# A hybrid decoder step: the scan's small products set between main ones, its taps made sooner and loaded behind the first swap

## The chip, the cores and the metric

The kernel runs on one NeuronCore of a Trainium2 chip. The metric is device time in microseconds for one execution. Engines named below: PE (TensorE, matrix products; its weight loads are listed apart as PEld), DVE (VectorE), ACT (ScalarE), POOL (GpSimd, here only an issuer of transfers) and SP (SyncE, the other issuer). Each engine takes its instructions in the order of the program; between engines stand semaphores.

## The reference

One layer of a decoder trunk on 576 tokens (512 of a new sequence, 8 x 8 of sequences that go on). One input projection feeds a diagonal complex state space (64 groups of 16 channels, 64 complex states each) and a gated short convolution; both are gated, projected, merged, projected again and normalised.

```
proj = jnp.einsum('bld,dn->bln', x, w_in)
u_a, z_a, b_c, c_c, h_c, z_c, g_a, g_c = jnp.split(proj, SPLIT_POINTS, axis=-1)
# state space, per group: h_l = lam * h_(l-1) + B_bar u_l
y = jnp.einsum('blgp,gcp->blgc', h_re, c_re) - jnp.einsum('blgp,gcp->blgc', h_im, c_im)
y = jax.nn.gelu(y.reshape(bt, L, D_SSM) + d * uf)
y = y * jax.nn.sigmoid(y @ w_glu)
y_a = (y * jax.nn.silu(z_a)) @ w_out_a
y_c = (b_c * conv3(c_c * h_c) * jax.nn.silu(z_c)) @ w_out_c
out = (jax.nn.sigmoid(g_a) * y_a + jax.nn.sigmoid(g_c) * y_c) @ w_o
y = layer_norm(DN_ALPHA * x + out)
```

## The kernel before

All matrix products are split: a weight `w_raw` is rounded by ACT to `w_hi` (fp32r), DVE makes the rest `w_lo = w_raw - w_hi`, and each product is the sum of three (`w_hi` with `xh`, `w_hi` with `xl`, `w_lo` with `xh`). The unit of the program is a **half**: 8 slices of 128 rows of one weight block, for each slice three pairs of main products (a pair is the two token halves of 288 columns, into the two banks of `acc`), 48 products in all (L596 to L609). The halves are numbered through: 0 to 15 make `u`, 16 to 79 the convolution, 80 to 95 `z_a`, 96 to 159 the gates, then come the GLU, the two output projections and the last one. The weights have three slots; at step h of its own loop ACT and DVE split the weight of half h + 2, when half h - 1 has left its slot.

Beside the halves 16 to 159 runs the scan of the state space, eight blocks of 8 groups, one every 16 halves. `ssm_step(h, off)` says which block has its step `off` at half h; `off` counts from the block's first half, 16 + 16 b. Engines look at it in their own loops, each after its work for the half. Where a half is odd, the evacuation of `acc` on ACT at that step waits for the end of the half, so that what follows it in ACT's order runs at the start of the next half. A block's steps:

- POOL loads the block's matrices (`load_mats`), DVE makes `mb` (input), `lc` and `bbar` (output) from them; POOL loads `u_raw`.
- ACT and DVE split `lc`, `mb` and `u_raw` into `lch`/`lcl`, `lbh`/`lbl` and `uh`/`ul`.
- PE `states_in` (L618): 24 products of 128 weight columns with 72 columns each into `v_ps`, and behind them in the same function the **taps**: 8 products of 32 weight columns (`bbar`) with 128 columns of `lc`, in fp32, each into its own quarter of `y_ps`' partitions.
- ACT takes `v_ps` to `v_st` and the taps to `k_st`. The taps are split into `k_hi` and `k_lo`, stored to `k_dram` (`store_k`) and loaded back, shifted, as `lth` and `ltl` in 16 transfers (`load_lt`).
- `v_st` and `v_sw` (its two halves of partitions swapped by two transfers, `swap`) are turned by DVE and scanned (`scan`, ends with `s_ready`), swapped a second time and turned back (`turn_back`) into `st`, which shares `u_raw`. From it ACT and DVE make `hh` and `hl`.
- PE `outputs` (L638): 48 products with 72 columns into `y_ps`. ACT takes them to `y_pre`; a GELU on DVE and ACT; POOL stores `y_pre` to `y_dram` (`store_y`).

`states_in` stands whole in front of half 7 of the block, `outputs` whole in front of half 19. When all blocks are done, SP loads `y_dram` back, one slice in each of 8 halves from `Y_LOAD` on; ACT and DVE split them into `yh` and `yl`. PE waits for all 8 `yl` in front of half 160, the GLU. `ones` (L687) is a full-width fp32 product in the last projection.

Of the kernel before, what the change touches and what calls it, by code (L numbers as in the profile page):

```python
# [60 lines left out]
Y_LOAD = SSM0 + SSM_PER * (BLK - 1) + 23  # L61
# [31 lines left out]
def build(nc, d):  # L93
# [275 lines left out]
    def _(sp):  # L369
# [32 lines left out]

        for h in range(H_U, H_CONV):
            load_half(h + 4)
            if h % 4 >= 2:
                s, n = h % 2, h // 4 * 2 + h % 2
                sp.wait_ge(u_evac, n + 1)
                sp.dma_start(u_dram[n], u_stage[s][:, :]).then_inc(u_stored[s], 16)
        for h in range(H_CONV, H_GLU):
# [11 lines left out]
            if Y_LOAD <= h < Y_LOAD + NB:  # L421
                n = h - Y_LOAD
                if n == 0:
                    sp.wait_ge(y_made, BLK)
                    sp.wait_ge(y_stored, U_LOAD * (BLK - 1))
                if n == NB - 1:
                    sp.wait_ge(y_stored, U_LOAD * BLK)
                if n >= 2:
                    sp.wait_ge(yl_ready, n - 1)
                sp.dma_start(y_in[n % 2][:, :], y_dram[n]).then_inc(y_loaded[n % 2], 16)  # L430
# [77 lines left out]
    def _(pool):  # L508
# [40 lines left out]
        def load_lt(b):  # L549
            pool.wait_ge(k_stored, 32 * (b + 1))  # L550
            if b == 0:
# [13 lines left out]
        def scan_moves(h):  # L565
            if (b := ssm_step(h, -1)) is not None:
                load_mats(b)
            if (b := ssm_step(h, 2)) is not None:
# [7 lines left out]
            if (b := ssm_step(h, 11)) is not None:  # L576
                store_k(b)
            if (b := ssm_step(h, 13)) is not None:
                load_lt(b)
            if (b := ssm_step(h, 24)) is not None:  # L580
                store_y(b)

        store_mq()
        for h in range(SSM0 - 1, SSM0 + SSM_PER * (BLK - 1) + 25):
# [3 lines left out]
    def _(pe):  # L588
# [7 lines left out]
        def half(h, par, mh_, ml_, k0, first, last, per_block=None, ts=(0, 1)):  # L596
            pe.wait_ge(lo_ready, h + 1)
            s = h % NW
            for k in range(KH):
# [18 lines left out]
        def states_in(b):  # L618

            pe.wait_ge(lbl_ready, b + 1)  # L620
            pe.wait_ge(ul_ready, b + 1)
            if b:
                pe.wait_ge(v_evac, b)
            for g in range(NG):
                ins = pe.matmul(out_of(v_ps, g), lbh[:, g, :], uh[:, g, :], start=True, stop=False)  # L625
                ins = pe.matmul(out_of(v_ps, g), lbh[:, g, :], ul[:, g, :], start=False, stop=False)  # L626
                ins = pe.matmul(out_of(v_ps, g), lbl[:, g, :], uh[:, g, :], start=False, stop=True)  # L627
            ins.then_inc(v_done, 1)
            pe.wait_ge(lc_ready, b + 1)
            if b:  # L630
                pe.wait_ge(y_evac, b)
            for g in range(NG):
                x, q = divmod(g, 4)
                ins = pe.matmul(y_ps[32 * q:32 * q + 32, 0, x * P:(x + 1) * P], bbar[:, g, :],
                                lc[:, g, 0:T, :].rearrange("p t c -> p (t c)"), start=True, stop=True)
            ins.then_inc(k_done, 1)

        def outputs(b):  # L638
            pe.wait_ge(hl_ready, b + 1)
            pe.wait_ge(lcl_ready, b + 1)  # L640
            pe.wait_ge(lt_loaded, LT_LOAD * (b + 1))
            pe.wait_ge(k_evac, b + 1)
            for g in range(NG):
                o = out_of(y_ps, g)
                ch, cl = (t[:, g, :, :].rearrange("p t c -> p (t c)") for t in (lch, lcl))
# [880 lines left out]
```

## Time and profile before

| | |
|---|---|
| median of 3 runs | 1616.14 us (1606.73 to 1617.73) |
| the profiled execution | 1612.88 us, its span 1611.0 us |
| PE busy | 1574.2 us, 98% of the span |
| DVE, ACT, POOL busy | 821.0, 442.7, 188.7 us |
| mean granted clock of PE | 0.984 |
| chain that ended last | PE 93%, DVE 5% |

The profile page gives busy time by engine, the chain of work that ended last, and groups of instructions; the trace behind it gives rows in order of time. A matmul's start is its issue, its end is modelled and includes the way through the array, so that products that follow each other overlap in the rows; the distance from start to start is what counts. A granted clock of 1.00 is 2.4 GHz, 0.50 is 1.2 GHz, and values between are means over a stretch.

### The profile page before, as it was taken

Reading aid. Unit: us, or ns where it says so; the run is one execution under the profiler, and the core shown is the slowest. Engines: PE = TensorE matmul, PEld = TensorE weight load, DVE = VectorE, ACT = ScalarE, POOL = GpSimd, SP = SyncE. Lnnn points to the kernel's source line nnn. Section 1 sums busy time; section 2 is a strip of 40 time slices with the busy share of each in tenths; the row PEclk is TensorE's granted clock in tenths of the full one; section 3 lists DMA queues with packets and bytes.
Section 4 is the critical chain, followed back from the end, with each engine's and each line's share of the span. In section 5 each row is a group of like instructions: output and inputs, shape, how many; then the busy total and the mean of one; then the engine's idle time right before and its main releaser. Section 6 shows DMA issues by size and latency. Waiting matters only on the chain.

```text
span 1611.0 us, 27255 instructions
## 1 busy us (share of the span) xinstructions
PE 1574.2 (98%) x11852; PEld 1569.7 (97%) x11852; DVE 821.0 (51%) x1147; ACT 442.7 (27%) x565; POOL 188.7 (12%) x348
## 2 busy tenths in 40 slices
PE   8999999999999999999999999999999999999994
PEld 8999999999999999999999999999999999999994
DVE  5977274464463553543523523223743355566887
ACT  4222222222222122222222222222421122333444
POOL 0110041121211311212212212010000000000000
PEclk9999999999999999999999999999999999999997
DMA  8352362362453543634734625244544443455673
GB/s 306 104 154 85 99 169 78 115 145 66 138 118 99 141 113 116 167 108 120 176 89 135 155 82 162 82 146 151 178 148 131 130 129 116 150 190 192 183 224 106
DMA packets 87304, 221.23 MB, mean 137 GB/s; under 512 B 19728, under 2 KB 28432, under 8 KB 87184
## 3 DMA queue, kind: packets, MB, share of 16 engines
q1 hardware_dynamic: 71312, 188.78, 37.4%
q0 software_dynamic: 15872, 30.70, 8.8%
q8 instruction: 93, 1.52, 0.4%
q14 instruction: 27, 0.22, 0.0%
HBM read 186.55 MB, written 28.16 MB: 133 GB/s over the span
## 4 chain that ended last, share of the span: by engine, by line
PE 93%; DVE 5%; SPq 1%; issue 1%; DMA 0%; ACT 0%; DVEq 0%
PE acc L606 88%; DVE w_lo L926 1%; SPq L397 1%; PE y_ps L651 0%; PE y_ps L650 0%; PE y_ps L648 0%; PE y_ps L649 0%; DMA w_raw<-in_w 0%; PE y_ps L647 0%; DVE r_all L1410 0%; PE v_ps L627 0%; PE v_ps L626 0%; PE y_ps L646 0%; PE v_ps L625 0%; DVE r_all L1409 0%
## 5 line engine op out<-in xcount | busy, mean ns | idle before, releaser
L606 PE MATMUL acc<-xh,w_hi 128*128 128x288 f32 x2560 | 557.0, 299 | 10.2 <-DVE w_lo L926 10.2
L606 PE MATMUL acc<-xl,w_hi 128*128 128x288 f32 x2560 | 554.5, 298 | 0.0
L606 PE MATMUL acc<-xh,w_lo 128*128 128x288 f32 x2560 | 554.5, 298 | 0.0
L926 DVE TENSOR_TENSOR w_lo<-w_raw,w_hi 128x1024 fp32r<-128x1024 f32 x264 | 322.8, 1223 | 411.1 <-ACT w_hi L719 409.6
L719 ACT ACTIVATE w_hi<-w_raw 128x1024 fp32r<-128x1024 f32 x264 | 278.7, 1057 | 610.8 <-PE acc L606 594.1
L606 PEld LDWEIGHTS acc<-xh,w_hi 128*128 128x128 f32 x2560 | 416.5, 191 | 12.2 <-DVE w_lo L926 7.3
L606 PEld LDWEIGHTS acc<-xl,w_hi 128*128 128x128 f32 x2560 | 416.0, 191 | 0.0
L606 PEld LDWEIGHTS acc<-xh,w_lo 128*128 128x128 f32 x2560 | 415.9, 191 | 0.0
L606 PE MATMUL acc<-mh,w_hi 128*128 128x288 f32 x512 | 151.4, 296 | 0.0
L606 PE MATMUL acc<-mh,w_lo 128*128 128x288 f32 x512 | 150.7, 294 | 0.0
L606 PE MATMUL acc<-ml,w_hi 128*128 128x288 f32 x512 | 150.7, 294 | 0.0
L606 PEld LDWEIGHTS acc<-mh,w_hi 128*128 128x128 f32 x512 | 96.0, 188 | 0.2
L606 PEld LDWEIGHTS acc<-ml,w_hi 128*128 128x128 f32 x512 | 96.0, 188 | 0.2
L606 PEld LDWEIGHTS acc<-mh,w_lo 128*128 128x128 f32 x512 | 96.0, 187 | 0.0
L833 ACT ACTIVATE out_st<-acc 128x576 f32<-128x576 f32 x32 | 20.8, 651 | 205.1 <-PE acc L606 205.1
L563 POOL DMA_DIRECT2D y_dram<-y_pre x64 | 33.6, 531 | 295.3 <-DVE y_pre L1206 274.7
L606 PE MATMUL acc<-gcl,w_hi 128*128 128x288 f32 x256 | 55.0, 296 | 0.0
L606 PE MATMUL acc<-gch,w_lo 128*128 128x288 f32 x256 | 55.0, 296 | 0.0
L606 PE MATMUL acc<-gah,w_hi 128*128 128x288 f32 x256 | 55.0, 296 | 0.0
L606 PE MATMUL acc<-gal,w_hi 128*128 128x288 f32 x256 | 55.0, 296 | 0.0
L606 PE MATMUL acc<-gah,w_lo 128*128 128x288 f32 x256 | 55.0, 296 | 0.0
L606 PE MATMUL acc<-gch,w_hi 128*128 128x288 f32 x256 | 55.0, 296 | 0.0
(266 smaller groups left out, 1530.7 us busy)
## 6 DMA issues: line engine op xcount, KB each, us to landing
w_raw<-in_w SPq DMA_DIRECT2D x264, 512.0 KB, 3.8
sg_dram<-out_st SPq DMA_DIRECT2D x32, 288.0 KB, 4.5
v_sw<-v_st POOLq DMA_DIRECT2D x32, 144.0 KB, 4.9
gc_in<-sg_dram SPq DMA_DIRECT2D x16, 288.0 KB, 2.8
sz_in<-sg_dram SPq DMA_DIRECT2D x16, 288.0 KB, 2.8
x_in<-in_xT SPq DMA_DIRECT2D x32, 144.0 KB, 2.2
outT<-o_st SPq DMA_DIRECT2D x32, 144.0 KB, 1.8
mb<-mq_dram POOLq DMA_DIRECT2D x8, 512.0 KB, 8.4
```

The costliest lines, as they stand in the source:

```text
L397: sp.dma_start(k_dram[part, b, :, :, 0:KROW - T * GC].rearrange("x p n -> p x n"), zeros[:, :, :]).then_inc(zeros_stored, 16)
L563: pool.dma_start(dst[j], y_pre[GC * j:GC * j + GC, :, :]).then_inc(y_stored, 16)
L606: ins = pe.matmul(acc[:, par, t, 0:TH], w, m[:, k0 + k, t * TH:(t + 1) * TH], start=first and k == 0 and n == 0, stop=last and k == KH - 1 ...
L719: act.activation(w_hi[h % NW][:, :], w_raw[:, h % NW, :], ACT.Copy).then_inc(hi_ready, 1)
L833: act.activation(two(out_st[n % 4][:, :]), halves_of(acc[:, n % 2]), ACT.Sigmoid).then_inc(g_sig, 1)
L926: dve.tensor_tensor(w_lo[h % NW][:, :], w_raw[:, h % NW, :], w_hi[h % NW][:, :].bitcast(F32), ALU.subtract).then_inc(lo_ready, 1)
```

## The change

- On PE the small products no longer stand in a row. `half` takes a list `beside` and calls its functions after each pair of main products (24 times a half). `taps` is a function of its own: one tap after every third pair of half 7. `states_in` is set after every second pair of halves 9 and 10, 12 products in each; `outputs` after two of three pairs of halves 19, 20 and 21, 16 in each.
- The splits of the inputs move: `lch`, `lbh`, `uh` on ACT to step 7, `lbl` and `ul` on DVE to step 8, `lcl` to step 9. The taps are evacuated at step 8, split by steps 10 and 11 and stored at step 11; the states are evacuated at step 11, the sums and the first swap are at step 12, the scan at 13, `turn_back` at 15, `hh` at 16, `hl` as before at 17. The output's steps move by two or three halves.
- On POOL `load_lt` stands behind the first swap and ahead of the second, and waits for `v_done`, since `lth` and `ltl` lie over `lbh` and `lbl`. `load_u` moves by one step.
- `turn_table` on DVE waits for the block before's `st_ready`.
- At the end SP loads the `y` slices two at a time, from one half later on, and ACT and DVE split two in each of halves 154 to 157.

```diff
-Y_LOAD = SSM0 + SSM_PER * (BLK - 1) + 23
+Y_LOAD = SSM0 + SSM_PER * (BLK - 1) + 24
...
+            if h == Y_LOAD:
+                sp.wait_ge(y_made, BLK)
+                sp.wait_ge(y_stored, U_LOAD * (BLK - 1))
+                load_y(0)
+                load_y(1)
+            if Y_LOAD + 2 <= h < Y_LOAD + 5:
+                load_y(2 * (h - Y_LOAD) - 2)
+                load_y(2 * (h - Y_LOAD) - 1)
...
             pool.wait_ge(k_stored, 32 * (b + 1))
+            pool.wait_ge(v_done, b + 1)
...
-            if (b := ssm_step(h, 9)) is not None:
+            if (b := ssm_step(h, 11)) is not None:
+                store_k(b)
+            if (b := ssm_step(h, 12)) is not None:
                 pool.wait_ge(v_ready, b + 1)
                 swap(v_sw, v_st, v_swapped)
-            if (b := ssm_step(h, 12)) is not None:
+                load_lt(b)
+            if (b := ssm_step(h, 13)) is not None:
                 pool.wait_ge(s_ready, b + 1)
                 swap(v_sw, v_st, s_swapped)
...
+                    for emit, b, part in beside:
+                        emit(b, part, 3 * k + n)
...
+        def states_in(b, part, at):
+
+            if part == 0 and at == 0:
+                pe.wait_ge(lbl_ready, b + 1)
+                pe.wait_ge(ul_ready, b + 1)
+                if b:
+                    pe.wait_ge(v_evac, b)
+            if at % 2:
+                return
+            g, m = divmod(12 * part + at // 2, 3)
...
+        def taps(b, part, at):
+
+            if at == 0:
+                pe.wait_ge(lc_ready, b + 1)
+                if b:
+                    pe.wait_ge(y_evac, b)
+            if at % 3:
+                return
+            g = at // 3
...
+            if at % 3 == 2:
+                return
+            g, m = divmod(16 * part + at // 3 * 2 + at % 3, 6)
...
-            if (b := ssm_step(h, 7)) is not None:
-                states_in(b)
-            if (b := ssm_step(h, 19)) is not None:
-                outputs(b)
+            beside = [(emit, b, part) for emit, off, part in ((states_in, 9, 0), (states_in, 10, 1), (taps, 7, 0),
+                                                              (outputs, 19, 0), (outputs, 20, 1), (outputs, 21, 2))
+                      if (b := ssm_step(h, off)) is not None]
...
-            if (b := ssm_step(h, 3)) is not None:
+            if (b := ssm_step(h, 7)) is not None:
                 act.wait_ge(lc_ready, b + 1)
...
-            if (b := ssm_step(h, 4)) is not None:
                 act.wait_ge(lb_ready, b + 1)
...
+            if (b := ssm_step(h, 8)) is not None:
+                dve.wait_ge(lbh_ready, b + 1)
+                dve.tensor_tensor(lbl[:, :, :], mb[:, :, :, :].rearrange("p g c s -> p (g c s)"),
+                                  lbh[:, :, :].bitcast(F32), ALU.subtract).then_inc(lbl_ready, 1)
+                dve.wait_ge(uh_ready, b + 1)
+                dve.tensor_tensor(flat(ul), flat(u_raw), flat(uh).bitcast(F32), ALU.subtract).then_inc(ul_ready, 1)
```

How rows on PE move, at the taps of the first block. Before, behind the states' products and ahead of half 7 (a row is a line of the kernel, the operation, what is written from what, and columns; L606 are main products, L634 the taps):

```order
L627 MATMUL v_ps<-uh,lbl 128x72
L625 MATMUL v_ps<-uh,lbh 128x72
L626 MATMUL v_ps<-ul,lbh 128x72
L627 MATMUL v_ps<-uh,lbl 128x72
L634 MATMUL y_ps<-lc,bbar 32x128 x8
L606 MATMUL acc<-xh,w_hi 128x288 x2
L606 MATMUL acc<-xl,w_hi 128x288 x2
```

In the changed kernel, inside half 7 (L611 are the main products, L650 the taps):

```order
L611 MATMUL acc<-xh,w_hi 128x288 x2
L650 MATMUL y_ps<-lc,bbar 32x128
L611 MATMUL acc<-xl,w_hi 128x288 x2
L611 MATMUL acc<-xh,w_lo 128x288 x2
L611 MATMUL acc<-xh,w_hi 128x288 x2
L650 MATMUL y_ps<-lc,bbar 32x128
L611 MATMUL acc<-xl,w_hi 128x288 x2
L611 MATMUL acc<-xh,w_lo 128x288 x2
```

The eight taps, which followed each other, now have six main products between one and the next.

On DVE, around the inputs of the states of the second block. Before, in steps 5 and 6 (L926 is the split of a weight, L1183 and L1186 make `lbl` and `ul`):

```order
L926 TENSOR_TENSOR w_lo<-w_raw,w_hi 128x1024
L1291 TENSOR_TENSOR conv_t_91<-conv_t_91,acc 128x576
L1183 TENSOR_TENSOR lbl<-mb,lbh 128x1024
L1186 TENSOR_TENSOR ul<-u_raw,uh 128x576
L926 TENSOR_TENSOR w_lo<-w_raw,w_hi 128x1024
L1206 TENSOR_TENSOR y_pre<-y_pre,scr 128x576
```

In the changed kernel, in steps 6 to 9 (L943 is the split of a weight, L1197 and L1200 make `lbl` and `ul`):

```order
L943 TENSOR_TENSOR w_lo<-w_raw,w_hi 128x1024 x2
L1318 TENSOR_TENSOR gate_t<-gate_t,acc 128x576
L1320 TENSOR_TENSOR conv_t_91<-conv_t_91,gate_t 128x576
L1223 SCALAR_TENSOR_TENSOR scr_78<-y_pre 128x576
L1224 SCALAR_TENSOR_TENSOR scr_78<-scr_78,y_pre 128x576
L943 TENSOR_TENSOR w_lo<-w_raw,w_hi 128x1024
L1197 TENSOR_TENSOR lbl<-mb,lbh 128x1024
L1200 TENSOR_TENSOR ul<-u_raw,uh 128x576
L943 TENSOR_TENSOR w_lo<-w_raw,w_hi 128x1024
```

`lbl` and `ul` stand three halves later in DVE's order, behind the end of half 7 and the split of half 10's weight; the first product that reads them stands two halves later than before.

On ACT, in the same steps of the changed kernel (L735 rounds a weight, L826 is the evacuation at the end of half 7):

```order
L735 ACTIVATE w_hi<-w_raw 128x1024
L826 ACTIVATE gate_t<-acc 128x576
L757 ACTIVATE lch<-lc 128x1024
L760 ACTIVATE lbh<-mb 128x1024
L763 ACTIVATE uh<-u_raw 128x576
L735 ACTIVATE w_hi<-w_raw 128x1024
L773 ACTIVATE k_st<-y_ps 128x256
```

The three roundings, which stood in two steps of their own, now stand between that evacuation and the rounding of half 10's weight.

## Rows read from the trace of the kernel before

**Rows 1.** The page's first part: busy us by engine (share of span) and instructions.

```profile
PE 1574.2 (98%) x11852; PEld 1569.7 (97%) x11852; DVE 821.0 (51%) x1147; ACT 442.7 (27%) x565; POOL 188.7 (12%) x348
```

**Rows 2.** Busy us by stretch (first to first states' product); granted clock third last.

```profile
161.85:272.95 111.10, 111.10 (x858) 110.86 (x857) 56.92 (x70) 25.22 (x33) 20.06 (x37) 1.00 0.39 114
272.95:387.17 114.22, 114.22 (x858) 113.98 (x857) 56.90 (x70) 25.22 (x33) 23.37 (x43) 0.97 0.43 114
...
837.82:950.43 112.61, 112.61 (x858) 112.37 (x857) 46.08 (x52) 27.70 (x35) 22.88 (x43) 0.98 0.48 130
```

**Rows 3.** The same view, at one row of outputs and around the GLU's start.

```profile
353.00:364.20 11.20, 11.20 (x71) 11.20 (x70) 3.20 (x5) 2.66 (x3) 0.00 (x0) 0.70 0.18 56
1119.00:1125.40 6.40, 4.01 (x19) 3.81 (x18) 1.98 (x2) 2.28 (x3) 0.00 (x0) 0.73 0.46 156
```

**Rows 4.** Weight loads in order of time (start, us, what), end of an outputs' row.

```profile
247.15 0.19 PEld L651 LDWEIGHTS y_ps<-hh,lcl 128*128 128x128 f32 x1
247.26 0.30 PEld L606 LDWEIGHTS acc<-xh,w_hi 128*128 128x128 f32 x2
247.51 0.32 PEld L606 LDWEIGHTS acc<-xl,w_hi 128*128 128x128 f32 x2
247.78 0.32 PEld L606 LDWEIGHTS acc<-xh,w_lo 128*128 128x128 f32 x2
```

**Rows 5.** Weight loads around the taps of the first block.

```profile
164.31 0.19 PEld L627 LDWEIGHTS v_ps<-uh,lbl 128*128 128x128 f32 x1
164.54 0.38 PEld L634 LDWEIGHTS y_ps<-lc,bbar 128*32 128x32 f32 x16
165.12 0.30 PEld L606 LDWEIGHTS acc<-xh,w_hi 128*128 128x128 f32 x2 [0.20 <-issue]
```

**Rows 6.** The products there, and all taps (duration ns, min/median/max).

```profile
164.33 0.28 PE L627 MATMUL v_ps<-uh,lbl 128*128 128x72 f32 x1
164.54 0.65 PE L634 MATMUL y_ps<-lc,bbar 128*32 128x128 f32 x16
...
L634 PE MATMUL y_ps<-lc,bbar x128: 272/273/297, 164.5 to 953.5; 128*32 128x128 f32 x128
```

**Rows 7.** Load of a full-width fp32 product, and the main product before it.

```profile
1489.23 0.32 PEld L687 LDWEIGHTS v_ps<-acc_d,ones 128*128 128x128 f32 x2
...
1489.23 0.29 PE L606 MATMUL acc<-mh,w_lo 128*128 128x288 f32 x1
```

**Rows 8.** PE, ACT and DVE in order of time, at ends of halves.

```profile
282.72 0.43 PE L606 MATMUL acc<-xh,w_hi 128*128 128x288 f32 x2
...
282.92 0.65 ACT L810 ACTIVATE gate_t<-acc 128x576 f32<-128x576 f32 x1 [8.65 <-PE acc L606]
...
368.23 1.06 ACT L719 ACTIVATE w_hi<-w_raw 128x1024 fp32r<-128x1024 f32 x1 [7.04 <-PE acc L606]
369.20 1.04 ACT L745 ACTIVATE lbh<-mb 128x1024 fp32r<-128x1024 f32 x1
370.15 0.67 ACT L748 ACTIVATE uh<-u_raw 128x576 fp32r<-128x576 f32 x1
...
381.87 1.23 DVE L1183 TENSOR_TENSOR lbl<-mb,lbh 128x1024 fp32r<-128x1024 f32 x1
383.02 0.75 DVE L1186 TENSOR_TENSOR ul<-u_raw,uh 128x576 fp32r<-128x576 f32 x1
```

**Rows 9.** PE and DVE in order of time, in front of the GLU's first half.

```profile
1121.69 0.61 PE L606 MATMUL acc<-yh,w_hi 128*128 128x288 f32 x2 [2.39 <-issue]
...
1120.83 0.76 DVE L1320 TENSOR_TENSOR yl<-y_in,yh 128x576 fp32r<-128x576 f32 x1 [5.51 <-ACT yh L825]
```

**Rows 10.** POOL's issues in order of time; the swaps' median us to landing (last).

```profile
316.00 2.68 POOL L557 DMA_DIRECT2D lth<-k_dram  x5
...
330.30 1.05 POOL L557 DMA_DIRECT2D ltl<-k_dram  x2 [2.19 <-issue]
...
v_sw<-v_st POOLq DMA_DIRECT2D x32, 144.0 KB, 4.9
```

More of the change, by code:

```diff
@@ L594, in fresh, with half @@
             used[par] += 1
-        def half(h, par, mh_, ml_, k0, first, last, per_block=None, ts=(0, 1)):
+        def half(h, par, mh_, ml_, k0, first, last, per_block=None, beside=(), ts=(0, 1)):
             pe.wait_ge(lo_ready, h + 1)
@@ L616, in out_of @@
             return ps[:, t, at:at + CH]
[L618 to L645, printed above, removed]
-                pe.matmul(o, lth[:, g, :], uh[:, g, :], start=True, stop=False)
-                pe.matmul(o, lth[:, g, :], ul[:, g, :], start=False, stop=False)
-                pe.matmul(o, ltl[:, g, :], uh[:, g, :], start=False, stop=False)
-                pe.matmul(o, ch, hh[:, g, :], start=False, stop=False)
-                pe.matmul(o, ch, hl[:, g, :], start=False, stop=False)
-                ins = pe.matmul(o, cl, hh[:, g, :], start=False, stop=True)
-            ins.then_inc(y_done, 1)
+        def states_in(b, part, at):
[7 more added lines that the diff above has]
+            g, m = divmod(12 * part + at // 2, 3)
+            w, u = ((lbh, uh), (lbh, ul), (lbl, uh))[m]
+            ins = pe.matmul(out_of(v_ps, g), w[:, g, :], u[:, g, :], start=m == 0, stop=m == 2)
+            if (g, m) == (NG - 1, 2):
+                ins.then_inc(v_done, 1)
@@ new lines, in outputs @@
+        def outputs(b, part, at):
+            if part == 0 and at == 0:
+                pe.wait_ge(hl_ready, b + 1)
+                pe.wait_ge(lcl_ready, b + 1)
+                pe.wait_ge(lt_loaded, LT_LOAD * (b + 1))
+                pe.wait_ge(k_evac, b + 1)
+            if at % 3 == 2:
+                return
+            g, m = divmod(16 * part + at // 3 * 2 + at % 3, 6)
+            ch, cl = (t[:, g, :, :].rearrange("p t c -> p (t c)") for t in (lch, lcl))
+            w, v = ((lth[:, g, :], uh), (lth[:, g, :], ul), (ltl[:, g, :], uh), (ch, hh), (ch, hl), (cl, hh))[m]
+            ins = pe.matmul(out_of(y_ps, g), w, v[:, g, :], start=m == 0, stop=m == 5)
+            if (g, m) == (NG - 1, 5):
+                ins.then_inc(y_done, 1)
@@ L731, in scan_steps @@
         def scan_steps(h):
-            if (b := ssm_step(h, 19)) is not None:
+            if (b := ssm_step(h, 22)) is not None:
                 act.wait_ge(y_done, b + 1)
@@ L758, in scan_steps @@
                    .then_inc(k_evac, 1)
-            if (b := ssm_step(h, 9)) is not None:
+            if (b := ssm_step(h, 10)) is not None:
                 act.wait_ge(kd_ready, b + 1)
@@ L1094, in turn_table @@
         def turn_table(b):
+            if b:
+                dve.wait_ge(st_ready, b)
             gs = slice(b * NG, (b + 1) * NG)
@@ L1180, in scan_steps @@
                                   ALU.subtract).then_inc(lcl_ready, 1)
-            if (b := ssm_step(h, 5)) is not None:
-                dve.wait_ge(lbh_ready, b + 1)
-                dve.tensor_tensor(lbl[:, :, :], mb[:, :, :, :].rearrange("p g c s -> p g (c s)"),
-                                  lbh[:, :, :].bitcast(F32), ALU.subtract).then_inc(lbl_ready, 1)
-                dve.wait_ge(uh_ready, b + 1)
-                dve.tensor_tensor(flat(ul), flat(u_raw), flat(uh).bitcast(F32), ALU.subtract).then_inc(ul_ready, 1)
-            if (b := ssm_step(h, 8)) is not None:
+            if (b := ssm_step(h, 9)) is not None:
+                add_d(b)
+            if (b := ssm_step(h, 12)) is not None:
                 chunk_sums(b)
-            if (b := ssm_step(h, 10)) is not None:
+            if (b := ssm_step(h, 13)) is not None:
+                scan(b)
+            if (b := ssm_step(h, 11)) is not None:
                 dve.wait_ge(kh_ready, b + 1)
@@ L1192, in scan_steps @@
                    .then_inc(kl_ready, 1)
-            if (b := ssm_step(h, 11)) is not None:
-                scan(b)
-            if (b := ssm_step(h, 14)) is not None:
+            if (b := ssm_step(h, 15)) is not None:
                 turn_back(b)
-            if (b := ssm_step(h, 20)) is not None:
+            if (b := ssm_step(h, 23)) is not None:
                 dve.wait_ge(y_evac, b + 1)
```

61 lines of the change are left out of this document (31 added, 30 removed).

## The prediction

> **What bounds the kernel now.** I read the page's first part, then the granted clock by stretches, then the products and weight loads of TensorE (PE) in order of time, and last the engines that feed it. PE is busy 1574.2 of 1611.0 us, the next engine, DVE, 821.0 [rows 1]. So the sum is made on PE's line: how long each product holds it, at which clock, and where it stands.
>
> Eight blocks of the scan hang on PE's line. From the first small product of one block to that of the next PE does the same 858 instructions, yet [rows 2] show 111.10 us at a granted clock of 1.00 in three stretches, 114.22 or 114.23 at 0.97 in three, and 112.61 at 0.98 in the last. The lost time is 3.12 + 3.12 + 3.13 + 1.51 = 10.9 us. It lies at the row of 48 output products: the stretch from 353.00, such a row and what follows, has a mean clock of 0.70 [rows 3], 1.2 GHz for part of it where the rest of the span has 2.4. The other fall inside the matrix phases is at 1121.7, where PE stands 2.39 us because the last `yl` is only begun at 1120.83 [rows 9]; 1119.00 to 1125.40 has 0.73 [rows 3].
>
> **The small products of 128 weight columns** (24 for the states and 48 for the outputs in each block, 576 in all) are no longer set in a row. In a row they follow each other by their loads: the last one's load starts at 247.15, that of the main product behind it at 247.26, so 0.11 us each [rows 4]. A pair of main products takes 0.27 (247.51 to 247.78), 0.133 each, more than a load, so main loads are hidden. A load starts when the product before it starts, never two ahead. Set alone, the small product's load hides under the main product before it, but the next main product's load can start only with the small product and takes its 0.11, of which the small product (72 columns against 288) covers a quarter. The price is again 0.11: 576 x 0.11 = 63 us before and after. Ends: 0.03 us each (a quarter of 0.133) if the next load were hidden too, a gain of 45 us, which the one-ahead order of [rows 4] excludes; 0.133 if the small product costs as much as a main one, a loss of 13. I take 0.
>
> **The clock.** Between the small products now stand two or four main ones, and no stretch is left in which PE only does loads. So I book all 10.9 us as gained; the other end is 0.
>
> **The taps** are 8 products in each block with 32 weight columns, in fp32, recorded as two passes each. Before, eight stand in a row behind the states and use four column tiles at once: 16 loads start from 164.54 on within 0.38 us [rows 5], 16 products fill 0.65 [rows 6]. At both ends of this row PE waits. The last full-width load starts at 164.31; by the pace of 0.11 the next would start at 164.42, but starts at 164.54. Behind the taps the main load starts at 165.12, after 0.20 of idle. In both places the load starts 0.07 before the recorded end of the last product of the other width (164.33 + 0.28 = 164.61; 164.54 + 0.65 = 165.19) [rows 5, 6]. That it is the width and not fp32 is shown by [rows 7]: a full-width fp32 load (`ones`) starts at 1489.23, in the same moment as the main product before it.
>
> Cost of the row before: without it the main load would start at 164.42, now 165.12, so 0.70 a block, 5.6 us in all.
>
> Cost of one tap alone: its load starts 0.07 before the recorded end of the main product (0.29 long), 0.22 after that product's start. Its second pass starts 0.13 after its first (four tile sets in a row: 0.65 less one product's 0.27 is 0.38 over three steps) and is recorded 0.27 long, so the next main load starts 0.13 + 0.27 - 0.07 = 0.33 later, and needs 0.11. From main product to main product that is 0.22 + 0.33 + 0.11 = 0.66 where it was 0.133: 0.53 us for each tap. The change sets all 8 taps of a block alone, each behind its own pair: 64 x 0.53 = 33.9, less 5.6, is **+28.3 us**. Ends: 0.22 each (two passes, no standing), +8.5; 0.70 each (as dear as the whole row), +39.2.
>
> The Trainium skill, "TensorEngine Tiling (Array Packing)", section Tiling Modes, says that changing the tiling mode, not merely the tile, drains the engine. It gives no duration; the trace agrees, with 0.12 and 0.20 us of standing at the two changes. By that rule 16 changes of mode become 128.
>
> **The inputs of the states.** `lbl` and `ul` are made at 381.87 and 383.02 [rows 8] for products at 387.17 [rows 2], some 3.4 us ahead. Now ScalarE (ACT) makes `lch`, `lbh` and `uh` in step 7 behind the evacuation at the end of half 7, and only then `w_hi` of half 10; DVE takes `w_lo` of half 10 first, then `lbl` and `ul`, in step 8; PE wants `ul` behind the first pair of half 9. Counted from the start of half 8: ACT starts 0.20 after the half's first product (282.72, 282.92); the evacuation holds it 0.55, `lch` 0.97 (the shape and step of 368.23 to 369.20), `lbh` 0.95, `uh` 0.6, `w_hi` 1.06: 4.33. DVE then needs 1.15 for `w_lo`, 1.15 for `lbl`, 0.75 for `ul`: 7.4 us [rows 8]. PE is there after 48 products of 0.133 and one pair: 6.67. It waits 0.73, and the load of the waiting product, 0.11, is no longer hidden: 0.85 a block, **+6.8 us**. Ends: 0, and 1.2 a block. Behind the waiting product stand all main products of the half; nothing else is late, since ACT and DVE are one half ahead with the weights.
>
> **The end of the scan.** The two-at-a-time loads of `y` end two halves sooner (step 157 instead of 159), so the last `yl` comes a half before PE wants it. That gives back the 2.39 us and the low clock behind it, 6.4 x 0.27 = 1.7: **-4.1 us**. SyncE's queue now stands at half 152 for the last block's `y`; behind it is the weight load of half 157, wanted two halves later.
>
> **GpSimd's queue.** 16 loads of the taps now stand between the first and the second swap. Before, their issue runs from 316.00 to 331.35, 15.4 us [rows 10]. The first swap can go out about 5.5 us into half 12, so the second is issued near 23.7 and lands 4.9 later [rows 10], near 28.6, where DVE's `turn_back` (behind the products at the end of half 15) would begin at about 28.2 anyway. `hl` follows two steps later, near 40; PE wants it at 44.8. I book 0: cover 5 us, and what goes beyond it PE waits in each block. The new wait of `turn_table` on DVE's own `st_ready` is behind it in order and costs nothing.
>
> **Sum**, on the profiled execution's own 1612.9 us: -10.9 (clock) - 4.1 (end of scan) + 28.3 (taps) + 6.8 (inputs) = 20.1, so **1633 us**. The median of the runs shown, 1616.1, is 3.3 above this execution; the parts that vary (how many rows of outputs meet the low clock) are gone in the changed kernel, so I add nothing for it.
>
> **Rivals.**
> 1. A lone tap makes no stand: its load hides under the main product as other loads do. Price 0.22 a tap, so 1612.9 - 10.9 - 4.1 + 8.5 + 6.8 = 1613: not slower. It decides at (10.9 + 4.1 + 5.6 - 6.8) / 64 = 0.22 us a tap. For it: all other loads are hidden. Against it: both changes of width of [rows 5] stand. The Trainium skill, "TensorE: Matmul & The Clock Gate", Part 2, says that PE pulls a weight load ahead of running products if it goes to the background weights; by that rule this rival holds, but the rows on the taps do not show it at a change of width.
> 2. `lbl` and `ul` are in time, because a duration in the chain is shorter than taken: 1626.
> 3. The clock still falls in the halves with outputs: 1644. Against it: the states' row of the same pace, 24 long, never lowered it (three stretches with such a row stay at 1.00) [rows 2].
> 4. A new wait or a new fall: the second swap lands 8 us later than worked out, PE waits 3 us a block, 24 us, 1657; or the clock falls in the halves with taps, 3.1 each as in [rows 2], 25 us, 1658. Against the first: 5 us of cover; against the second: PE has more main products there than in the states' row.
>
> **How the numbers follow.** Chances: forecast 0.62 (1628 to 1640), rival 1 0.10, rival 2 0.10, rival 3 0.06, rival 4 0.12. The range 1618 to 1648 leaves out rival 1 and most of rival 4. About 1% is what a measurement of this kernel can tell from no change; against the median shown that is above 1632.3, so a part of the forecast (0.17) and rivals 2 and most of 1 count as the same: slower 0.45 + 0.18 = 0.63, same 0.17 + 0.10 + 0.07 = 0.34, faster 0.03 (the cheap end of rival 1).
>
> **What would show it.** Taps: weight loads of 32 columns each with an idle of PE's load line before the next main load, and about 10.6 us for a half with taps against 6.4. Inputs: PE waiting on `ul` eight times, 0.7 to 1.1 each. Clock: 1.00 from 100 us to the end of the scan. End of scan: no wait before the first `yh` product. I am wrong if a lone tap costs under 0.22 us, or if PE waits on `hl`.

## The result and the profile after

The changed kernel takes **1630.44 us** (median of 4 runs, 1630.02 to 1631.80). The kernel before, run beside it, takes 1616.93 (4 runs, 1606.73 to 1619.23). The ratio is 1.0102, with a 95% interval of 1.0080 to 1.0123: slower by about 1%. The forecast was 1633, with a range of 1618 to 1648. The profiled execution took 1630.72 us, its span is 1628.9. All differences below are made against the span of before, 1611.0, so 17.9 us are to be explained. By the medians it is 13.5: the profiled execution of before, 1612.88, lies 4.1 below its median.

The first part of the page (busy us, share of the span, instructions), which answers to [rows 1], and what PE waited for over the whole span (us in total, times, longest):

```profile
PE 1587.7 (97%) x11852; PEld 1560.2 (96%) x11852; DVE 821.3 (50%) x1147; ACT 442.7 (27%) x565; POOL 187.2 (11%) x348
```

```profile
PE acc L611 <- DVE w_lo L943: 10.6, 3, 7.7
PE v_ps L636 <- DVE lbl L1197: 2.7, 3, 0.9
PE v_ps L636 <- issue: 2.4, 4, 0.6
...
PE v_ps L636 <- DVE ul L1200: 0.6, 1, 0.6
```

PE is busy 13.5 us longer with the same 11852 instructions. The 10.6 us on `w_lo` all lie in the first 100 us, ahead of the scan. Line 636 is the states' product, and the eight waits of this line (2.7 + 2.4 + 0.6 = 5.7 us) are the eight blocks. The four put down to "issue" stand at the same product as the others; at those the view finds no releaser. PE never waits on `hl`.

Halves of the changed kernel, cut from the first main product of one to that of the next (columns: stretch, its us, busy us of PE, PEld, DVE, ACT and POOL with instruction counts, granted clock, DMA share, GB/s):

```profile
161.21:171.82 10.61, 10.61 (x66) 7.71 (x65) 1.23 (x1) 1.06 (x1) 0.00 (x0) 1.00 0.14 49
178.22:186.78 8.56, 7.92 (x62) 7.71 (x61) 3.39 (x5) 1.06 (x1) 0.00 (x0) 1.00 0.53 159
186.78:194.44 7.66, 7.66 (x62) 7.66 (x61) 1.23 (x1) 2.02 (x3) 0.73 (x1) 1.00 0.25 86
245.64:253.77 8.13, 8.13 (x66) 8.13 (x65) 6.00 (x8) 1.06 (x1) 0.53 (x2) 1.00 0.41 115
...
1134.79:1141.19 6.40, 6.40 (x50) 6.40 (x49) 1.23 (x1) 1.06 (x1) 0.00 (x0) 1.00 0.31 108
```

The last row is a half with main products alone: 6.40 us. The first row is half 7 with the eight lone taps: 10.61. The second and third are halves 9 and 10 with twelve states' products each: 8.56 where PE waits for `ul`, 7.66 where it doesn't. The fourth is a half with 16 outputs' products: 8.13. The clock is 1.00 in every one of them, and over the whole scan:

```profile
100.00:1150.00 1050.00, 1044.30 (x7808) 1019.48 (x7807) 458.05 (x555) 243.45 (x311) 176.60 (x325) 1.00 0.43 120
```

That answers to the 0.97, 0.98 and 0.70 of [rows 2, 3]. PE's idle in these 1050 us, 5.7, is the states' eight waits and nothing else.

The loads around a lone tap of the changed kernel in order of time (start, us; in brackets the idle of the load line before it), and below them the products:

```profile
161.08 0.32 PEld L611 LDWEIGHTS acc<-xh,w_hi 128*128 128x128 f32 x2
161.57 0.14 PEld L650 LDWEIGHTS y_ps<-lc,bbar 128*32 128x32 f32 x2 [0.16 <-issue]
161.90 0.30 PEld L611 LDWEIGHTS acc<-xl,w_hi 128*128 128x128 f32 x2 [0.20 <-issue]
```

```profile
161.21 0.43 PE L611 MATMUL acc<-xh,w_hi 128*128 128x288 f32 x2
161.57 0.41 PE L650 MATMUL y_ps<-lc,bbar 128*32 128x128 f32 x2
161.90 0.53 PE L611 MATMUL acc<-xl,w_hi 128*128 128x288 f32 x2
162.27 0.43 PE L611 MATMUL acc<-xh,w_lo 128*128 128x288 f32 x2
```

The load of the tap stands 0.16 us and the main load behind it 0.20 at every one of the 64 taps; in [rows 5] the 0.20 stands once, behind the whole row. The products' line hides this: it shows no idle, yet from 161.21 to 162.27 PE does two pairs of main products and one tap in 1.06 us, where two pairs alone take 0.53. PE counts as busy while it stands, because the end of a product in the records is a model. The load line is the one to read here.

The inputs of the states in block 0, first ACT, then DVE, then PE:

```profile
172.02 0.65 ACT L826 ACTIVATE gate_t<-acc 128x576 f32<-128x576 f32 x1 [9.49 <-PE acc L611]
172.57 1.05 ACT L757 ACTIVATE lch<-lc 128x1024 fp32r<-128x1024 f32 x1
...
175.04 1.05 ACT L735 ACTIVATE w_hi<-w_raw 128x1024 fp32r<-128x1024 f32 x1
176.12 1.23 DVE L943 TENSOR_TENSOR w_lo<-w_raw,w_hi 128x1024 fp32r<-128x1024 f32 x1 [1.68 <-ACT w_hi L735]
177.26 1.22 DVE L1197 TENSOR_TENSOR lbl<-mb,lbh 128x1024 fp32r<-128x1024 f32 x1
178.40 0.75 DVE L1200 TENSOR_TENSOR ul<-u_raw,uh 128x576 fp32r<-128x576 f32 x1
```

```profile
179.29 0.27 PE L636 MATMUL v_ps<-uh,lbh 128*128 128x72 f32 x1 [0.64 <-DVE ul L1200]
```

It is one unbroken chain: evacuation, three roundings and `w_hi` on ACT, then three splits on DVE, from 172.02 to 179.15, and PE waits for its end. Each link starts when the one before it ends, and the first when PE has finished half 7; nothing in it waits for anything outside the chain. It is the work's place in this half, behind the evacuation and the weights, that makes PE wait.

### The profile page after: what moved, and what is told of

Read it like the earlier page. It is cut to its first block, busy times and chain, and to the rows that moved or that the text cites. A ratio compares the mean times of both kernels' runs of the same rounds, so it can differ in the third digit from the quotient of the medians.

```text
span 1628.9 us, 27262 instructions
## 1 busy us (share of the span) xinstructions
PE 1587.7 (97%) x11852; PEld 1560.2 (96%) x11852; DVE 821.3 (50%) x1147; ACT 442.7 (27%) x565; POOL 187.2 (11%) x348
## 3 DMA queue, kind: packets, MB, share of 16 engines
q8 instruction: 93, 1.52, 0.4%
## 4 chain that ended last, share of the span: by engine, by line
PE 91%; DVE 5%; SPq 2%; ACT 1%; issue 1%; DMA 0%; ACTq 0%; DVEq 0%
PE acc L611 88%; PE y_ps L650 1%; DVE w_lo L943 1%; PE y_ps L667 1%; SPq L397 1%; PE v_ps L636 1%; DVE r_all L1432 0%; DVE r_all L1431 0%; SPq L376 0%; ACT w_hi L735 0%; DVE lbl L1197 0%; DMA w_raw<-in_w 0%; ACT lbh L760 0%; DVE set L973 0%; SPq L383 0%
## 5 line engine op out<-in xcount | busy, mean ns | idle before, releaser
L611 PE MATMUL acc<-xl,w_hi 128*128 128x288 f32 x2560 | 576.1, 306 | 0.0
L611 PE MATMUL acc<-xh,w_lo 128*128 128x288 f32 x2560 | 569.8, 303 | 0.0
L611 PE MATMUL acc<-xh,w_hi 128*128 128x288 f32 x2560 | 556.0, 298 | 11.2 <-DVE w_lo L943 10.6
L943 DVE TENSOR_TENSOR w_lo<-w_raw,w_hi 128x1024 fp32r<-128x1024 f32 x264 | 322.8, 1223 | 426.6 <-ACT w_hi L735 424.6
L735 ACT ACTIVATE w_hi<-w_raw 128x1024 fp32r<-128x1024 f32 x264 | 278.8, 1057 | 611.1 <-PE acc L611 591.6
L611 PEld LDWEIGHTS acc<-xh,w_hi 128*128 128x128 f32 x2560 | 410.8, 189 | 12.1 <-DVE w_lo L943 7.7
L611 PEld LDWEIGHTS acc<-xl,w_hi 128*128 128x128 f32 x2560 | 405.2, 189 | 12.7 <-issue 12.7
L611 PEld LDWEIGHTS acc<-xh,w_lo 128*128 128x128 f32 x2560 | 406.3, 189 | 0.0
L611 PE MATMUL acc<-mh,w_hi 128*128 128x288 f32 x512 | 151.4, 296 | 0.0
L611 PE MATMUL acc<-mh,w_lo 128*128 128x288 f32 x512 | 150.7, 294 | 0.0
L611 PE MATMUL acc<-ml,w_hi 128*128 128x288 f32 x512 | 150.7, 294 | 0.0
L611 PEld LDWEIGHTS acc<-mh,w_hi 128*128 128x128 f32 x512 | 96.0, 188 | 0.2
L611 PEld LDWEIGHTS acc<-ml,w_hi 128*128 128x128 f32 x512 | 96.0, 188 | 0.2
L611 PEld LDWEIGHTS acc<-mh,w_lo 128*128 128x128 f32 x512 | 96.0, 187 | 0.0
L611 PE MATMUL acc<-gcl,w_hi 128*128 128x288 f32 x256 | 55.0, 296 | 0.0
L611 PE MATMUL acc<-gch,w_lo 128*128 128x288 f32 x256 | 55.0, 296 | 0.0
L611 PE MATMUL acc<-gal,w_hi 128*128 128x288 f32 x256 | 55.0, 296 | 0.0
L611 PE MATMUL acc<-gah,w_lo 128*128 128x288 f32 x256 | 55.0, 296 | 0.0
L611 PE MATMUL acc<-gch,w_hi 128*128 128x288 f32 x256 | 55.0, 296 | 0.0
L611 PE MATMUL acc<-gah,w_hi 128*128 128x288 f32 x256 | 55.0, 296 | 0.0
```

The costliest lines, as they stand in the source:

```text
L735: act.activation(w_hi[h % NW][:, :], w_raw[:, h % NW, :], ACT.Copy).then_inc(hi_ready, 1)
L943: dve.tensor_tensor(w_lo[h % NW][:, :], w_raw[:, h % NW, :], w_hi[h % NW][:, :].bitcast(F32), ALU.subtract).then_inc(lo_ready, 1)
```

## The experiments

Each experiment below starts from the changed kernel unless it says otherwise, and its ratio is against the kernel before on the same chip. The changed kernel itself was timed once, in a series in which before had 1616.93; in the series of the experiments before has 1613.1 to 1613.7. Differences in us against the changed kernel cross these series, and the halves in the traces are there to bear them out. Five questions were put: is it the lone change of width that costs (against its being fp32, or the number of taps); is it the order of three splits that makes PE wait; is the clock's return due to the spread of the outputs; does the last `yl` make the wait in front of the GLU; and does the place of the taps' load matter.

### The eight taps in a row again

```diff
-            if at % 3:
+            if at:
                 return
-            g = at // 3
-            x, q = divmod(g, 4)
-            ins = pe.matmul(...)
+            for g in range(NG):
+                x, q = divmod(g, 4)
+                ins = pe.matmul(...)
...
```

> The changed kernel with one thing undone: the eight taps of a block stand in a row again, behind the first pair of half 7. Theory (each change of weight width makes PE stand, so 8 changes there and back a block become one): the row costs two tile sets' passes more than one tap alone, 0.53 + 2 x 0.12 = 0.77 us a block, 6.2 us, in place of the 33.7 us that 64 lone taps cost (8 halves of 10.61 us against 6.4); 1630.4 - 33.7 + 6.2 = 1603. Rival (a tap costs its own 0.5 us wherever it stands, because it is fp32 in two passes): 1630.

Measured: 1603.29 us (1602.32 to 1603.59), ratio 0.9928 [0.9906, 0.9951]. That is 27.2 below the changed kernel, and below the kernel before. The half with the taps, and the loads at the row of taps:

```profile
161.74:168.90 7.16, 7.16 (x67) 6.80 (x65) 1.23 (x1) 1.06 (x1) 0.00 (x0) 1.00 0.22 73
```

```profile
162.09 0.38 PEld L650 LDWEIGHTS y_ps<-lc,bbar 128*32 128x32 f32 x16 [0.16 <-issue]
162.67 0.30 PEld L611 LDWEIGHTS acc<-xl,w_hi 128*128 128x128 f32 x2 [0.20 <-issue]
```

All eight taps together cost 7.16 - 6.40 = 0.76 us, with the same 0.16 and 0.20 of standing, once instead of eight times. Everything else of the change stays in. So setting each tap by itself accounts for the loss and more: without it the change is a gain of 0.7%.

### Lone taps with full-width weights

```diff
-            ins = pe.matmul(y_ps[32 * q:32 * q + 32, 0, x * P:(x + 1) * P], bbar[:, g, :],
+            ins = pe.matmul(y_ps[:, 0, x * P:(x + 1) * P], mb[:, g, :, :].rearrange("p c s -> p (c s)"),
```

> The changed kernel with each lone tap made full-width: its weights are 128 columns of mb (fp32) instead of 32 columns of bbar, so the taps' values are other numbers; everything else is done. Theory (the change of width makes PE stand): a lone fp32 product of 128 columns costs its two passes, about 0.11 each, its loads hidden or nearly: 64 x 0.22 = 14 instead of 33.7, 1611. Rival (fp32, or standing alone between main products, is what costs): 0.5 us each remain or more, 1630 to 1637.

Measured: 1611.37 us (1609.85 to 1612.36), ratio 0.9980 [0.9969, 0.9990]. The half, and the loads:

```profile
162.47:170.62 8.15, 8.15 (x66) 8.15 (x65) 1.23 (x1) 1.06 (x1) 0.00 (x0) 1.00 0.22 64
```

```profile
162.34 0.32 PEld L611 LDWEIGHTS acc<-xh,w_hi 128*128 128x128 f32 x2
162.60 0.32 PEld L650 LDWEIGHTS y_ps<-lc,mb 128*128 128x128 f32 x2
162.84 0.30 PEld L611 LDWEIGHTS acc<-xl,w_hi 128*128 128x128 f32 x2
```

No load stands. A lone fp32 tap of full width costs (8.15 - 6.40) / 8 = 0.22 us, two passes of 0.11 as in the cheap end of the prediction; with 32 columns it costs (10.61 - 6.40) / 8 = 0.53. It moves four times the weights in less than half the time. fp32 and standing alone are thus not the cause, and the change of width is: 0.31 us a tap. This agrees with the Trainium skill, "TensorEngine Tiling (Array Packing)", section Tiling Modes, which has the engine drain when the tiling mode changes.

### Two groups of four taps

```diff
-            if at % 3:
+            if at % 12:
                 return
-            g = at // 3
+            x = at // 12
+            for q in range(4):
+                g = 4 * x + q
...
```

> The changed kernel with the eight taps of a block in two groups of four (four different column tiles each), twelve pairs apart. Theory (the price belongs to the change of width, and four tiles run at once): a group costs about what one lone tap costs, 0.53 to 0.56, so half 7 takes 7.5 us and the time is 1630.4 - 33.7 + 16 x 0.55 = 1605.5. Rival (each tap has a price of its own even beside others, the row's 0.76 being a case of its own): half 7 near 8.5, 1614.

Measured: 1605.76 us (1604.53 to 1607.24), ratio 0.9953 [0.9937, 0.9969]. The half, and the loads at the first group:

```profile
159.95:167.45 7.50, 7.50 (x67) 6.78 (x65) 1.23 (x1) 1.06 (x1) 0.00 (x0) 1.00 0.23 70
```

```profile
160.31 0.16 PEld L651 LDWEIGHTS y_ps<-lc,bbar 128*32 128x32 f32 x8 [0.16 <-issue]
160.66 0.30 PEld L611 LDWEIGHTS acc<-xl,w_hi 128*128 128x128 f32 x2 [0.20 <-issue]
```

A group of four costs (7.50 - 6.40) / 2 = 0.55 us, hardly more than one lone tap, 0.53: the four lie in four column tiles and run together (their eight loads take 0.16, the two of a lone tap 0.14), and the row of eight costs 0.76. So the price is one of each pair of changes and not of each tap. What the changed kernel pays is their number: 64 pairs instead of 8.

### The roundings one step sooner

```diff
             act:
-            if (b := ssm_step(h, 7)) is not None:
+            if (b := ssm_step(h, 6)) is not None:
```

> The changed kernel with ACT's roundings of lc, mb and u_raw one step sooner (step 6, at the start of an even half, ahead of the evacuation at the end of half 7); DVE's lbl and ul stay in step 8. Theory (PE's wait at the first states' product is ACT's chain behind that evacuation): half 9 falls from 8.5 to 8.8 us to 7.66 like half 10, 5 x 0.85 + 3 x 1.15 = 7.7 us in all; 1630.4 - 7.7 = 1622.7. Rival (the time is the products' own, half 9 is dearer for another reason): 1630.

Measured: 1625.08 us (1624.5 in the profiled execution), ratio 1.0066 [1.0042, 1.0089]. It gives 5.4 us, less than expected. PE's wait at the states' product, and half 9 in block 0 and in block 1:

```profile
PE v_ps L636 <- issue: 0.9, 3, 0.3
```

```profile
177.68:185.38 7.70, 7.70 (x62) 7.70 (x61) 2.46 (x3) 1.06 (x1) 0.00 (x0) 1.00 0.41 142
...
292.05:300.27 8.22, 7.93 (x63) 7.72 (x62) 3.75 (x5) 1.06 (x1) 3.20 (x7) 1.00 0.57 177
```

In five blocks the wait is gone (7.70 against 7.66). In three, blocks 1 to 3, it only shrinks to 0.3: there DVE has, behind the end of half 7, two products of the convolution and then two parts of the GELU of the block before ahead of `w_lo`, and `lbl` and `ul` behind it are the chain again, now on DVE alone. Block 0 has no GELU there, block 4 one product in place of two, and in the last three blocks nothing of this stands behind the end of half 7. The expectation had treated `w_hi` as the last thing in the chain everywhere; that was wrong in three blocks of eight.

### Both edits

The taps in a row and the roundings one step sooner, in one kernel.

> Taps in a row and the roundings one step sooner together. If both terms are on PE's line and independent: 1630.4 - 27.5 - 7.7 = 1595, 1.3% below the kernel before (1616.9). If the wait for the inputs comes back once half 7 is 4 us shorter: 1600 to 1603.

Measured: 1597.23 us (1596.48 to 1598.59), ratio 0.9893 [0.9870, 0.9916]. Against the taps in a row alone the sooner roundings give 6.1 here, 5.4 above: the two gains add up within the spread of the runs, and the same three blocks are still at 8.2.

### Both, and the splits of DVE one step sooner

```diff
             dve:
-            if (b := ssm_step(h, 8)) is not None:
+            if (b := ssm_step(h, 7)) is not None:
```

> Taps in a row, ACT's roundings in step 6, and DVE's lbl and ul in step 7, ahead of the GELU's first part and of half 10's weight. In the kernel with the first two, half 9 still takes 8.2 us in the second to fourth block and 7.68 in the others. Theory (DVE's own chain, end of half 7, then the GELU's two operations, then w_lo, then lbl and ul, is what is left): half 9 is 7.66 everywhere, 3 x 0.52 = 1.6 less, 1597.2 - 1.6 = 1595.6. Rival (it comes from another wait): 1597.

Measured: **1594.65 us** (1594.56 to 1596.28), ratio **0.9887** [0.9870, 0.9905] against the kernel before. PE's longest waits over the span, of which none is in the scan, and the scan:

```profile
PE acc L611 <- DVE w_lo L942: 10.7, 3, 7.6
...
```

```profile
100.00:1100.00 1000.00, 1000.00 (x7697) 997.11 (x7696) 452.70 (x549) 240.96 (x307) 176.68 (x325) 1.00 0.46 124
```

In 1000 us of the scan PE has no idle and no low clock. Half 9 takes 7.68 in all eight blocks, which is the 1.6 us of the theory. The profiled executions of this kernel and the last lie 4.0 apart; the other 2.4 lie ahead of half 16, where both do the same. The kernel is 35.8 below the changed kernel, and with that kernel's gains kept and its two losses taken out it stays 18.5 below the kernel before (1613.11 on this chip).

### The outputs in a row again

From the fastest kernel: all 48 products of the outputs behind the first pair of half 19, as before, instead of 16 in each of halves 19 to 21.

```diff
-            if at % 3 == 2:
+            if at:
                 return
-            g, m = divmod(16 * part + at // 3 * 2 + at % 3, 6)
+            for i in range(6 * NG):
+                g, m = divmod(i, 6)
...
```

> The version best with the 48 output products of a block in a row again, behind the first pair of half 19. Theory (the row of products that only load lets the clock fall, now and then, and set apart they don't): the clock is at 1.2 GHz behind some of the eight rows, 3.1 us each, 1595.6 + 1.4 (0.112 instead of 0.108 a product) + 4 x 3.1 = 1609, from 1597 (none) to 1622 (all). Rival (the low clock before had another cause): no fall, 1597.

Measured: 1607.55 us (1606.40 to 1610.32), ratio 0.9963 [0.9950, 0.9976], 12.9 above the fastest kernel. Half 19 in three blocks:

```profile
242.07:255.33 13.26, 13.26 (x98) 13.26 (x97) 6.70 (x8) 1.06 (x1) 1.24 (x3) 0.87 0.31 92
...
692.32:704.06 11.74, 11.74 (x98) 11.74 (x97) 4.85 (x7) 1.06 (x1) 0.53 (x1) 1.00 0.42 119
...
803.37:818.24 14.87, 14.87 (x99) 14.87 (x98) 4.37 (x6) 1.06 (x1) 0.53 (x1) 0.77 0.28 90
```

The same products take 11.74 in two blocks, about 13.26 in four (clock 0.87) and about 14.87 in two (0.77), and PE's lines show no idle in any of them. Falls of 4 x 1.52 and 2 x 3.13 make 12.3 us. The row itself, where the clock stays, takes 11.74 - 6.40 = 5.34, the spread 3 x (8.13 - 6.40) = 5.19, so 1.2 more in eight blocks. Sum 13.5. Between the medians it is 12.9; the two profiled executions lie 15.7 apart, of which 13.5 lie in the scan and 1.7 ahead of half 16, where the kernels do the same. The low clock follows the row of outputs and goes when it is spread. Which blocks fall, and how far, no run here explains.

### The last `yl` two halves later

From the fastest kernel: `y` is loaded, rounded and split two halves later, so that the last `yl` again comes just when PE wants it.

```diff
-            if Y_LOAD + 2 <= h < Y_LOAD + 6:
-                y_high(2 * (h - Y_LOAD) - 4)
+            if Y_LOAD + 4 <= h < Y_LOAD + 8:
+                y_high(2 * (h - Y_LOAD) - 8)
...
```

> The version best with the pairs of y slices loaded and split two halves later, so that the last yl is again made behind the end of half 159. Theory: PE stands 2.4 to 2.6 us in front of the GLU and runs at 1.2 GHz behind it, 1595.6 + 4.1 = 1599.7. Rival (the wait is hidden or the clock holds): 1595.6 to 1598.

Measured: 1599.89 us (1599.74 to 1601.10), ratio 0.9916 [0.9898, 0.9934], 5.2 above the fastest kernel. PE's new wait, and the half behind it:

```profile
PE acc L611 <- issue: 3.0, 1, 3.0
```

```profile
1110.01:1117.99 7.98, 7.98 (x48) 7.98 (x49) 3.41 (x4) 0.68 (x1) 0.00 (x0) 0.79 0.76 251
```

The wait of 3.0 brings a half of 7.98 at a clock of 0.79 with it, where a half without it takes 6.40: 3.0 + 1.6 = 4.6 of the 5.2. This wait costs about half as much again as it is long. That is no rule: the eight waits for the states in the changed kernel, up to 0.9, bring no low clock, and a wait of 2.1 in front of half 12, ahead of the scan, is followed by a half at a clock of 0.79 in the trace of before and by one at 1.00 in that of the changed kernel.

### The taps' load behind the second swap

From the fastest kernel: the load stands where it stood before the change.

```diff
                 swap(v_sw, v_st, v_swapped)
-                load_lt(b)
             if (b := ssm_step(h, 13)) is not None:
                 pool.wait_ge(s_ready, b + 1)
                 swap(v_sw, v_st, s_swapped)
+                load_lt(b)
```

> The version best with the 16 loads of the taps behind the second swap again, as before the change. Theory (their place on GpSimd's queue is covered either way: hl and the loads are both there well ahead of half 19): no difference, 1594 to 1596, with the second swap issued some us sooner. Rival (the loads ahead of the second swap hold turn_back and the rest up, or loads behind it come too late for half 19): more than 3 us either way.

Measured: 1602.67 us (1598.13 to 1609.44, 8 runs), ratio 0.9931 [0.9911, 0.9950]: 8.0 slower than the fastest kernel where no difference was expected (by the ratios, since the two were timed on different chips, 0.44%, some 7 us). POOL's issues at one block in the fastest kernel, behind the taps' load:

```profile
327.79 1.06 POOL L546 DMA_DIRECT2D v_sw<-v_st  x2
328.84 0.66 POOL L530 DMA_DIRECT2D mb<-mq_dram  x1
```

The same stretch with the load behind the second swap, what DVE then waits for, and PE:

```profile
326.37 1.04 POOL L546 DMA_DIRECT2D v_sw<-v_st  x2 [11.65 <-DVE v_st L1172]
327.49 3.78 POOL L563 DMA_DIRECT2D lth<-k_dram  x7
...
344.11 0.63 POOL L530 DMA_DIRECT2D mb<-mq_dram  x1
```

```profile
DVE scr L1128 <- DMA b_blk<-in_b_blk: 57.5, 7, 12.8
```

```profile
PE acc L611 <- DVE w_lo L942: 14.7, 5, 7.3
```

POOL stands 11.65 us in front of the second swap, and only then issues the load. What comes behind it is not the taps, which are in time, but the next block's matrices: 344.11 instead of 328.84 (1.3 of this is a shift of the whole execution). DVE waits for the last of them, `b_blk`, in seven blocks, up to 12.8 us; in the fastest kernel this wait does not occur. DVE's `w_lo` stands behind that wait, and in two places of the scan it is late for PE, by 3.4 and 1.2 us; the other three waits of this line lie ahead of the scan in both kernels. The longer one is followed by a low clock. The two halves around it:

```profile
686.67:698.33 11.66, 8.30 (x66) 8.10 (x65) 5.00 (x7) 2.77 (x3) 3.17 (x6) 0.95 0.59 87
698.33:709.09 10.76, 10.76 (x65) 10.76 (x65) 6.80 (x8) 0.00 (x0) 0.53 (x1) 0.74 0.59 177
```

They take 11.66 and 10.76 where the fastest kernel takes 8.14 and 8.15, and a half with the shorter wait takes 9.51 for 8.14: 7.5 of this execution's 8.8. The other 1.3 lie ahead of half 16, where the kernels do the same. The expectation fell because it looked at the readers of what was moved, and not at what stands behind it in POOL's queue. This was tried on the fastest kernel; that the same wait would come in the changed kernel, whose order on POOL is the same, was not tried.

## Why the prediction was right, point by point

The terms as they stand in the rows above, against the span of before:

| Term | predicted us | in the rows us | from |
| --- | --- | --- | --- |
| Clock in the scan | -10.9 | -10.9 | 1.00 throughout; falls of [rows 2] gone |
| End of the scan | -4.1 | -4.1 | two halves of 6.40 for 8.95 and 7.98 |
| Taps | +28.3 | +28.2 | 8 x (10.61 - 6.40), less 8 x 0.69 before |
| Inputs of the states | +6.8 | +7.8 | half 9 against half 10 |
| Small products | 0 | -2.5 | below |
| POOL's queue | 0 | 0 | PE never waits on `hl` |
| Start | none | -0.6 | up to the first main product of half 16: 116.41 us, before 117.05 |
| Sum | +20.1 | +17.9 | span 1628.9 less 1611.0 |

**Taps: right, and shown.** 0.53 us for each was worked out from the two changes of width in [rows 5, 6], before a lone tap had been seen. The 0.33 from a tap's load to the next main load is there to the hundredth (161.57 to 161.90). The 0.69 of before is what halves 6 and 7 take with the small products between them (9.67 and 6.50), less two halves of 6.40 and 24 states' products at 0.112. Full-width taps, groups of four and the row of eight all bear it out. Rival 1, that a lone tap's load hides as others do, holds only where the width stays: then a tap costs 0.22, the price from which that rival was to decide. The pull-ahead that the Trainium skill describes in "TensorE: Matmul & The Clock Gate", Part 2, is seen in the full-width loads shown here (the fp32 one of 162.60 starts 0.13 ahead of its product, at 162.73), and in none of those shown that change the width (the tap's load and its product both start at 161.57).

**Inputs: right in mechanism, undersized by 1.** Rival 2, that `lbl` and `ul` are in time, is out: PE waits for them eight times. The recorded waits, 0.6 in five blocks and 0.9 in three, are in part shorter than the 0.7 named as a sign, but the first states' product comes 1.03 to 1.07 us behind the start of half 9 in those five, where it comes 0.26 behind that of half 10: 0.77 to 0.81 late, against the 0.73 of the prediction. Five blocks show the predicted 0.85 or a little more (8.51 to 8.56 against 7.66). The last three show 1.15. In their halves ACT's evacuation at the chain's head ends with a wait of ACT on its own result, which the chain of [rows 8], an evacuation of the other kind, does not have:

```profile
978.93 0.65 ACT L849 ACTIVATE out_st<-acc 128x576 f32<-128x576 f32 x1 [9.49 <-PE acc L611]
979.75 1.06 ACT L757 ACTIVATE lch<-lc 128x1024 fp32r<-128x1024 f32 x1 [0.17 <-ACT out_st L849]
```

`lch` starts 0.82 behind the evacuation's start where it is 0.55 in block 0 (172.02, 172.57). The 0.27 goes down the whole chain to PE, three times. What was mis-sized is the chain, which was taken from one block for all eight.

**Small products: not zero, but near it.** Spread, a states' product costs (7.66 - 6.40) / 12 = 0.105 us and an outputs' product (8.13 - 6.40) / 16 = 0.108; in a row they cost 0.112 and 0.111 (the mean step in the rows of before). That gives 1.3 us for the 192 states' products and 1.2 for the 384 outputs' products. Of the two ends in the prediction (a gain of 45, a loss of 13) the truth is near the value taken: spread or in a row, such a product costs about the 0.11 from load to load of [rows 4].

**Clock: right, and shown** by the outputs in a row again, which brought the falls back, and by 1.00 over the scan. Rival 3 is out. Rival 4 in its second form, a fall in the halves with taps, is out too: 1.00 in the first window of the profile after.

**End of the scan: right, and shown** by the later `yl`: the wait and the slow half behind it came back together. The last half of the scan and the GLU's first half in the kernel before, to set beside the 6.40 of the changed one:

```profile
1112.74:1121.69 8.95, 6.57 (x50) 6.36 (x49) 1.99 (x2) 3.28 (x4) 0.00 (x0) 1.00 0.25 97
1121.69:1129.67 7.98, 7.98 (x48) 7.98 (x49) 3.41 (x4) 0.75 (x2) 0.00 (x0) 0.79 0.76 247
```

In the changed kernel PE takes the first `yh` product, at 1141.19, with no idle before it.

**POOL's queue: right in the end, thin in its reading.** The loads do delay the second swap. DVE's wait for it in `turn_back` (us in total, times, longest):

```profile
DVE scr L1178 <- DMA v_sw<-v_st: 26.2, 8, 6.0
```

Those 26.2 us, 3.3 a block where the prediction had 0.4, all fell on DVE's slack, and rival 4 in its first form did not come: `hl` is done 1.9 to 9.5 us ahead of half 19, where the prediction had some 5. In the block with 1.9 it was close. What the prediction did not ask is the other side of this move: what would be late if the load had stayed behind the second swap. In the fastest kernel the last experiment makes it worth 7 to 8 us to have the load where the change put it. If that holds for the changed kernel too, which no run shows, this zero stood for a loss avoided and not for a move that doesn't matter.

**Start: luck.** The prediction called the fall at 1121.7 the only other one in the matrix phases. There is a third: half 12, ahead of the scan, takes 7.97 us at a clock of 0.79 in the trace of before (89.88 to 97.85) and 6.47 at 1.00 in that of the changed kernel, behind the same wait of 2.1. The kernels do the same there, and seven of the eleven traces of this case have this fall; what decides it is open. It gave the changed kernel's execution 1.5 us, and 0.9 went back elsewhere at the start; the change has no part in either.

**The size.** The sum was 20.1 and came out as 17.9. The difference of 2.2 is the small products (2.5), the start (0.6) and the taps (0.1) one way, the inputs (1.0) the other. The four runs of the changed kernel lie within 1.8 us where those of before lie within 12.5. That agrees with the number of rows of outputs that meet the low clock having varied from run to run, which the prediction named as gone; so does the mean granted clock, which is known for every run: among the 13 runs of before that stand beside the first experiments it is 0.985 in the fastest, 1611.62 us, and 0.979 in the slowest, 1620.42. Which rows met it isn't shown, since only one execution of each kernel has a trace.

## What to carry to other kernels

Read TensorE's weight loads and not its busy share: a change of the weights' width cost some 0.3 us here each time it was made and undone (0.53 less 0.22), so products of a narrow width belong in a row, or in groups that fill all column tiles, while the products of full width in fp32r cost nearly the same here in a row and apart (0.105 to 0.112). When a row of small products with nothing but loads lowers the clock, set them between large ones, and then follow each of their inputs back through every engine in every block that differs, since the order of a few roundings can take back half of it (here 7.8 of 15.0 us). For a transfer that is moved in a queue, ask who waits for what is behind it as well as who reads it.

## What the runs showed that was not expected

- **Four narrow products cost as much as one**, as the run's own expectation had it and the prediction had not asked. A lone 32-column product of fp32 took 0.53 us, a group of four in four column tiles 0.55, eight in two such groups back to back 0.76, and a full-width one 0.22.
- **PE grows busier while it stands.** PE's busy time rose by 13.5 us with the same instructions; the stands at the taps don't show in its idle. They show in that of the load line (span less busy time), which rose from 41.3 to 68.7 us; 23 of these are the 0.16 and 0.20 at 64 taps.
- **A late matrix load is dear.** DVE's 57.5 us of waiting for `b_blk` reached PE in two places of the scan only, with 4.6 us and one half at a low clock, yet the kernel became 7 to 8 slower, with a spread of 11 us between its runs where the fastest kernel has 1.7.
